# The last block's input projection: feature tiles in pairs with seven products, the token-major part and the recurrence in the same stage

## The chip, the cores and the metric

One core of one Trainium2 chip. The time is that of the device for one launch, in microseconds (us); most executions of one kernel agree within 0.3%. Engines: TensorE (PE, matmuls; PEld its weight loads), VectorE (DVE), ScalarE (ACT), GpSimd (POOL), SyncE (SP). PE and ACT and DVE also reach PSUM, the memory that matmuls write; all reach SBUF.

## What is computed

A model of two blocks on a sequence of 2048 vectors of 1024. The first block (two layers of attention, convolution and Fourier mixing) is not touched. The second is, cut to its projection and to the recurrence that the change moves:

```python
h = rmsnorm(x, norm_w) * (1.0 + scale) + shift
u = h @ w_in
a_x, a_g, hg_q, hg_f, hg_i, hg_g, ssd_z, ssd_xbc, ssd_dt = split(u, ...)
xa = causal_conv(a_x, lru_conv_w, lru_conv_b)                # 4 taps
ya = rg_lru(xa, ...) * silu(a_g)                             # 512 wide
log_f, k_in = log(sigmoid(hg_f)), sigmoid(-hg_f)             # with lower bounds
xbc = silu(causal_conv(ssd_xbc, ssd_conv_w, ssd_conv_b))     # 1536 wide
...
def rg_lru(x, wa, ba, wx, bx, lam):
    r, i = sigmoid(x @ wa + ba), sigmoid(x @ wx + bx)        # by heads
    log_a = -8 * r * softplus(-lam)
    b = sqrt(-expm1(2 * log_a)) * (i * x)
    return scan of h[t] = exp(log_a)[t] * h[t-1] + b[t]
```

The projection has 41 tiles of 128 features (4 of a_x and 12 of ssd_xbc with a convolution, 4 of hg_f with logarithm and a running sum in chunks, 20 with a silu or gate, 1 of ssd_dt) and 512 features of hg_i, which the mixers want with tokens on the partitions.

## The kernel before, in words

Matmuls are in fp32r; for full accuracy each factor is split into a head (a rounded copy, ACT) and a rest (what is left of it, a subtraction), and each product is three matmuls: head by head, rest by head, head by rest (`PARTS`, line 288). A tile of 128 features by 512 tokens over 1024 inputs is so 3 x 8 matmuls of 128x128 by 128x512.

Stages follow each other; a stage ends with a barrier of all engines. The two that the change replaces:

- `project` (line 291, here under the name in_2): h stands in SBUF whole, [128, 2, 8, 2048], head and rest, made at the start (scale on DVE, head with the shift on ACT at L470, rest on DVE). Then 41 feature tiles of 2048 tokens each: SP loads 512 KB of weights (L414), ACT makes their head (L463, 128x1024), POOL their rest (L615), PE runs 96 matmuls (L436 for the first two tiles, L450 for the others) into one of two PSUM buffers of a tile, and ACT empties it. A convolved tile has four taps on DVE (L546, L549, 128x2048), a decay tile three activations on ACT and a chain with a scan on DVE (L556 to L564). All stores are issued by POOL (L625 to L629), behind its subtractions.

```python
for c in range(NCH):
    for n, (i, j) in enumerate(PARTS):
        for k in range(KT):
            mm = nc.tensor.matmul(ps[:, q, c * W:(c + 1) * W], wp[:, q, i, k], h[:, j, k, c * W:(c + 1) * W],
```

- `tokens_lru` (line 1835, under the name hi_2): hg_i as 16 token tiles (L1909, 24 matmuls each), and between them the recurrence RG-LRU in 8 units of one 128-wide tile and half of the sequence: two gate products on PE in fp32 (L1898), sigmoids, Tanh, Exp, Square and Sqrt on ACT (L1942 to L1955), products and the scan on DVE (L1997 to L2009). Its input is read back from where the projection stored it.

Then `mixers` (L2036) and `project_out`. The order of the work is written out by hand in each engine's program; engines wait for each other by semaphores, and each engine and each DMA queue works in the order written. In both stages the functions on ACT, DVE and POOL run tile by tile.

Of the kernel before, what the change touches and what calls it, by code (L numbers as in the profile page):

```python
# [16 lines left out]
F32 = mybir.dt.float32  # L17
# [3 lines left out]
ALU = mybir.AluOpType  # L21
# [1813 lines left out]
def tokens_lru(nc, name, h, N, w, NW, out, x_d, wa_d, ba_d, wx_d, bx_d, lam_d, gate_d, out_d):  # L1835
# [3 lines left out]


    NT, LT = N // P, LW // P
    HN = N // 2
    U = 2 * LT
    PER = NT // U
    with Stage(nc, name) as s:
        wt, wp = s.sb("w", [P, 2, NW]), s.sb("wp", [P, 2, KT, NW], F32R)
        ob = s.sb("ob", [P, 2, NW])
        A, R, I, T = (s.sb(n, [P, 2, HN]) for n in ("A", "R", "I", "T"))
        wa, wx, par = s.sb("wa", [P, LT, P]), s.sb("wx", [P, LT, P]), s.sb("par", [P, 3, LT])
        dec, z, carry = s.sb("dec", [P, 2, LT]), s.sb("z", [P, 6, LT]), s.sb("carry", [P, 1])  # L1850
# [12 lines left out]
        def _(sp):
            for dst, src in ((wa, wa_d), (wx, wx_d)):
                sp.dma_start(dst[:], src).then_inc(const_in, 16)
            for i, v in enumerate((ba_d, bx_d, lam_d)):
                sp.dma_start(par[:, i], v).then_inc(const_in, 16)
            for k in range(KT):
                wait(sp, parted, k - 1)
                sp.dma_start(wt[:, k % 2], w[:, k]).then_inc(w_in[k % 2], 16)  # L1870
            for t in range(NT):
                sp.wait_ge(emptied, t + 1)
                sp.dma_start(out[t], ob[:, t % 2]).then_inc(stored[t % 2], 16)
            for q in range(2):
                sp.wait_ge(stored[q], 16 * (NT // 2))

        @block.gpsimd
        def _(pool):
            for u in range(2):
                pool.dma_start(A[:, u], x_d[0, :, cols(u)]).then_inc(x_in[u], 16)  # L1880
            for u in range(U):
                pool.wait_ge(multiplied, u + 1)
                pool.dma_start(I[:, u % 2], gate_d[u // 2, :, cols(u)]).then_inc(g_in[u % 2], 16)
                pool.wait_ge(scanned, u + 1)
                pool.dma_start(out_d[u // 2, :, cols(u)], T[:, u % 2]).then_inc(lru_out[u % 2], 16)
                if u + 2 < U:
                    pool.dma_start(A[:, u % 2], x_d[(u + 2) // 2, :, cols(u)]).then_inc(x_in[u % 2], 16)
            for q in range(2):
                pool.wait_ge(lru_out[q], 16 * (U // 2))

        @block.tensor
        def _(pe):
            def unit(u):
                pe.wait_ge(x_in[u % 2], 16 * (u // 2 + 1))
                wait(pe, sig, 2 * u)
                for half, wg in enumerate((wa, wx)):
                    for c in range(HN // CH):
                        mm = nc.tensor.matmul(psG[:, half, c * CH:(c + 1) * CH], wg[:, u // 2], A[:, u % 2, c * CH:(c + 1) * CH],  # L1898
                                              start=True, stop=True)
                mm.then_inc(gates, 1)  # L1900

            def token(t):
                if t >= 4:
                    pe.wait_ge(emptied, t - 3)
                for n, (i, j) in enumerate(PARTS):
                    for k in range(KT):
                        if t == 0 and n < 2:
                            pe.wait_ge((led, parted)[n], k + 1)
                        mm = nc.tensor.matmul(ps[:, t % 4, :NW], h[:, j, k, t * P:(t + 1) * P], wp[:, i, k],  # L1909
                                              start=(n + k == 0), stop=(n == 2 and k == KT - 1))  # L1910
                mm.then_inc(mm_done, 1)

            pe.wait_ge(const_in, 16 * 5)
            for u in range(U):
                unit(u)
                for t in range(u * PER, (u + 1) * PER):
                    token(t)

        @block.scalar
        def _(act):  # L1920
            def empty(t):
                act.wait_ge(mm_done, t + 1)
                if t >= 2:
                    act.wait_ge(stored[t % 2], 16 * (t // 2))
# [10 lines left out]
            for k in range(KT):  # L1935
                head(k)
# [1086 lines left out]
```

## Time and profile before

| | |
|---|---|
| three runs | 4535.79, 4541.79 and 4542.97 us, median 4541.79 |
| profiled execution | 4536.25 us, its span 4534.6 us |
| granted clock of PE, mean over the span | 0.936 |
| busy share of the span | PE 87%, DVE 55%, ACT 35%, POOL 24% |
| first load of `project` in_2 | 2550.86 us |
| first load of the mixers | 3642.94 us |

The first row is the metric, from runs without a profile; the profiled execution has a time of its own, beside the span from its first to its last instruction, on which the starts of all rows are counted. The clock is a share of 2.4 GHz. Lines (L450) are those of the kernel before; in the part on the change, of the changed kernel.

### The profile page before, as it was taken

The numbers are of one execution on the slowest core, as the hardware profiler recorded it, in microseconds if no ns is written. First come the engines' busy times: TensorE is split into PE (matmuls) and PEld (weight loads), VectorE is DVE, ScalarE is ACT, GpSimd is POOL, SyncE is SP. The second block draws the span as 40 slices with busy tenths as digits, with TensorE's granted clock in tenths as the row PEclk, the third lists the DMA queues.
The fourth block names the chain that finished last, engine by engine and source line by source line (L and its number), as shares of the span: only waits on it lengthen the run. The fifth ranks groups of instructions, "written<-read, shape, count | busy, mean of one in ns | idle before, by whom it ended". The sixth has DMA issues, their size and how long they took to land. (4 is left out here: it accounts for less than half of the span.)

```text
span 4534.6 us, 51807 instructions
## 1 busy us (share of the span) xinstructions
PE 3932.5 (87%) x19448; PEld 3243.2 (72%) x19448; DVE 2488.9 (55%) x3379; ACT 1576.4 (35%) x2589; POOL 1070.6 (24%) x879
## 2 busy tenths in 40 slices
PE   4659998798796999879889799999997968886998
PEld 2548886687575888768657588878885757775886
DVE  2645943687375594378736643330000479995564
ACT  3331102676222110267522212231111755554331
POOL 1421110121111111012111111111110046664454
PEclk7779999899997999989999899999998989998999
DMA  6341122422474112232245421131111356554453
GB/s 236 106 164 56 70 79 88 100 64 83 142 248 142 59 70 79 89 100 66 83 154 205 170 84 70 70 144 70 77 75 65 127 153 151 148 140 162 177 193 114
DMA packets 315762, 529.50 MB, mean 117 GB/s; under 512 B 26790, under 2 KB 203686, under 8 KB 299592
## 3 DMA queue, kind: packets, MB, share of 16 engines
q1 hardware_dynamic: 277002, 353.97, 25.0%
q0 software_dynamic: 38544, 172.69, 10.2%
q8 instruction: 131, 2.15, 0.2%
q14 instruction: 85, 0.70, 0.1%
HBM read 373.57 MB, written 153.00 MB: 116 GB/s over the span
## 5 line engine op out<-in xcount | busy, mean ns | idle before, releaser
L450 PE MATMUL in_ps<-h,in_wp 128*128 128x512 f32 x6624 | 1508.4, 390 | 10.0 <-POOL in_wp L615 10.0
L450 PEld LDWEIGHTS in_ps<-h,in_wp 128*128 128x128 f32 x6624 | 1247.2, 188 | 270.9 <-POOL in_wp L615 11.6
L1714 PE MATMUL out_ps<-out_y,out_wp 128*128 128x512 f32 x2976 | 689.2, 393 | 33.1 <-ACT out_y L1569 25.9
L1714 PEld LDWEIGHTS out_ps<-out_y,out_wp 128*128 128x128 f32 x2976 | 562.0, 189 | 159.7 <-issue 31.8
L585 DVE SCALAR_TENSOR_TENSOR cy<-cu,in_cw,cy 128x2048 f32<-128x2048 f32 x120 | 314.5, 2621 | 4.3
L898 PE MATMUL att_O<-att_pT,att_vs 128*128 128x512 f32 x960 | 302.1, 423 | 0.0
L513 ACT ACTIVATE in_ob<-in_ps 128x2048 f32<-128x2048 f32 x37 | 69.7, 1884 | 664.0 <-PE in_ps L450 664.0
L1631 POOL TENSOR_TENSOR out_wp<-out_w,out_wp 128x2048 fp32r<-128x2048 f32 (+1 forms) x48 | 192.5, 4010 | 412.6 <-ACT out_wp L1562 412.4
L615 POOL TENSOR_TENSOR in_wp<-in_w,in_wp 128x1024 fp32r<-128x1024 f32 x75 | 201.4, 2687 | 284.4 <-ACT in_wp L463 249.7
L1022 DVE TENSOR_TENSOR att_pT<-att_T,att_pT 128x512 fp32r<-128x512 f32 x320 | 219.5, 686 | 73.4 <-ACT att_pT L951 65.1
L1977 DVE TENSOR_SCALAR hi_z<-hi_z 128x4 f32<-128x4 f32 x1 | 0.2, 172 | 463.6 <-ACT hi_z L1934 463.6
L1001 DVE CUSTOM_DVE_ANT_0 att_S<-att_S,att_mk,att_nsink 128x640 f32<-128x640 f32 x256 | 227.0, 887 | 8.0 <-PE att_S L878 7.7
L951 ACT ACTIVATE att_pT<-att_T 128x512 fp32r<-128x512 f32 x320 | 190.3, 595 | 89.0 <-PE att_T L886 88.8
L940 ACT ACTIVATE att_prob<-att_S,att_nm 128x640 f32<-128x640 f32 x256 | 203.7, 796 | 49.6 <-DVE att_nm L1001 44.7
L463 ACT ACTIVATE in_wp<-in_w 128x1024 fp32r<-128x1024 f32 x75 | 79.3, 1057 | 371.2 <-ACTq L481 226.1
L436 PE MATMUL in_ps<-h,in_wp 128*128 128x512 f32 x576 | 144.0, 414 | 63.9 <-ACT h L470 63.9
L886 PE MATMUL att_T<-att_ident,att_prob 128*128 128x128 f32 x1280 | 193.4, 274 | 0.0
L436 PEld LDWEIGHTS in_ps<-h,in_wp 128*128 128x128 f32 x576 | 113.4, 198 | 94.5 <-ACT in_wp L463 65.1
L832 POOL TENSOR_TENSOR att_qs<-att_qf,att_qs 64x512 fp32r<-64x512 f32 x64 | 82.2, 1285 | 384.6 <-ACT att_qs L933 384.6
L629 POOL DMA_DIRECT2D gates<-in_ob x36 | 20.6, 573 | 630.2 <-ACTq L516 630.2
L898 PEld LDWEIGHTS att_O<-att_pT,att_vs 128*128 128x128 f32 x960 | 157.2, 190 | 14.9 <-DVE att_pT L1022 0.9
L886 PEld LDWEIGHTS att_T<-att_ident,att_prob 128*128 128x128 f32 x1280 | 152.3, 141 | 10.9 <-DVE att_pT L1022 0.4
(485 smaller groups left out, 6209.3 us busy)
## 6 DMA issues: line engine op xcount, KB each, us to landing
in_w<-in_w_in SPq DMA_DIRECT2D x75, 512.0 KB, 3.3
gates<-in_ob POOLq DMA_DIRECT2D x36, 1024.0 KB, 4.2
out_w<-in_w_out SPq DMA_DIRECT2D x32, 1024.0 KB, 4.8
out_mw<-in_w_ada_rows SPq DMA_DIRECT2D x48, 512.0 KB, 3.6
att_qf<-q SPq DMA_DIRECT2D x64, 256.0 KB, 4.3
out_yr<-y SPq DMA_DIRECT2D x16, 1024.0 KB, 7.0
x<-out_x POOLq DMA_DIRECT2D x64, 256.0 KB, 3.8
out_yr<-y SPq DMA_DIRECT2D x32, 512.0 KB, 5.6
```

What stands on the lines that cost most here:

```text
L436: mm = nc.tensor.matmul(ps[:, q, cc], wp[:, q, i, k], h[:, j, k, cc], start=(n + k == 0), stop=(n == 2 and k == KT - 1))
L450: mm = nc.tensor.matmul(ps[:, q, c * W:(c + 1) * W], wp[:, q, i, k], h[:, j, k, c * W:(c + 1) * W], start=(n + k == 0), stop=(n == 2 and k ...
L585: stt(y[:, t], u[:, t, k:k + N], cw31[:, t, k:k + 1], y[:, t], ALU.mult, ALU.add).then_inc(tapped, 1)
L615: pool.tensor_tensor(wp[:, q, 1], wt[:, q], wp[:, q, 0].bitcast(F32), ALU.subtract).then_inc(parted, 1)
L886: tr = nc.tensor.transpose(psT[:, n % 2, j * P:(j + 1) * P], prob[:, b % 2, 2 * j + g, kt * P:(kt + 1) * P], ident[:])
L898: mm = nc.tensor.matmul(psO[:, b % 2], vs[:, at, part, g * HD:g * HD + P], pT[:, r, side], start=(u + n == 0), stop=(u == U - 1 and n == 2))
L940: nc.scalar.activation(prob[:, b % 2, hh], psS[:, n % 2, S0:S0 + NK], ACT.Exp, bias=nm[:, b % 2, hh:hh + 1], scale=-1.0, accum_out=den[:, ...
L951: nc.scalar.activation(pT[:, m % 4, 0], psT[:, n % 2], ACT.Copy).then_inc(led, 1)
L1001: nc.vector.tensor_tensor_reduce(out=S, in0=S, in1=m, scale=1.0, scalar=nsink[:, 1, hh:hh + 1], op0=ALU.add, op1=ALU.min, accum_out=nm[:, ...
L1022: tt(pT[:, m % 4, 1], psT[:, n % 2], pT[:, m % 4, 0].bitcast(F32), ALU.subtract).then_inc(freed, 1)
L1631: pool.tensor_tensor(wp[:, u % NW, 1], wt[:, u % 2], wp[:, u % NW, 0].bitcast(F32), ALU.subtract).then_inc(parted, 1)
L1714: mm = nc.tensor.matmul(ps[:, u % NB, :W], wp[:, u % NW, a, k], y[:, c % 2, b, k], start=(i + k == 0), stop=(i == 2 and k == KY - 1))
```

## The change

`project` in_2 and `tokens_lru` become one stage, `project_lru` (lines 1835 to 2645 of the changed kernel). What it does otherwise:

- **Seven products.** The sequence is worked in two halves of 1024 tokens. Two feature tiles by two times 512 tokens, over inputs in two groups of 512, are a 2x2 by 2x2 product, done with seven products of blocks and sums of blocks in place of eight. Each is 3 x 4 matmuls of 128x128 by 128x512. There are 22 pairs and one single tile (dt, two plain products of 24) in each half. Of each weight pair, DVE makes four sums of 128x512 (`sums`, L2437 to L2442); of the columns of x, POOL makes 16 sums and differences per half (`difference`, L2111 to L2121). Head and rest are made of each of the seven factors: 128x512 on ACT (`head`, L2232) and POOL (`rest`, L2103), in a ring of four, three ahead of PE. `sums` waits until POOL has made the sixth rest of the pair before.
- **Adding up.** Products land in three PSUM banks per pair; ACT copies the first (L2252) and empties one (L2266), DVE adds the others (`second` L2462, `fourth` L2467 and L2469, `upper` L2478, `lower` L2484, 128x512 with an input in PSUM). PE waits for `second` before product 3 (the fourth) of a pair, for the copy before product 4, for `fourth` before 5 and 6.
- **Order.** Plain pairs and convolved or decay pairs alternate (`KINDS`). Taps and decay sums on DVE are done in the pairs that follow, in two parts, between the additions.
- **hg_i** is projected feature-major too, as two pairs per half, and turned by 64 transposes on PE and a copy on ACT.
- **The recurrence** of one tile and half stands inside a plain pair (its two gate products, before products 4 and 6) and the convolved pair behind it (the rest). Its input and its gate are loaded back by SP.
- All loads and stores are issued by SP; POOL issues none. Weights are loaded once per half.

```diff
-            project(nc, "in_2", h, SEQ, t["w_in_2"], [("conv", 4, ax, 1.0), ("conv_silu", 12, xbc, 1.0), ("decay", 4, (hk, hcum, hkc), 1.0),
-                                                      (ACT.Silu, 20, gates, 1.0), (ACT.Copy, 1, dt, 1.0)],
...
-            tokens_lru(nc, "hi_2", h, SEQ, t["w_hi_2"], HW, hi, ax, t["lru_wa_2"], t["lru_ba_2"], t["lru_wx_2"], t["lru_bx_2"],
...
+        project_lru(nc, "in_2", t["w_in_2"], (xT, row12, gain2[:, :, 0], mod2[:, 0:KT, 0]), (t["taps_2"], t["tap_bias_2"]),
...
+    KINDS = ["silu", "conv"] * 2 + ["silu", "conv_silu"] * 4 + ["silu", "decay"] * 2 + ["silu", "conv_silu"] * 2 + ["single"] + ["hi"] * 2
+    SINGLE, LRU0, LT = 20, 4, LW // P
+    RING, AHEAD, NOB = 4, 3, 4
...
+            return (a[:, lo], S[:, 1], b[:, lo], S[:, 0], a[:, hi], S[:, 2], b[:, hi])[n]
...
+        @block.gpsimd
...
+            for g in range(AHEAD):
+                rest(g)
+            difference(0, 2)
+            difference(0, 1)
+            for i in range(NU):
...
+                for n in range(7 if pair(i) else 2):
+                    rest(base(i) + n + AHEAD)
+                    if v == 0 and n == 0:
+                        difference(p, 3)
+                        difference(p, 6)
...
+            def product(i, n):
+                g = base(i) + n
+                if n == 0:
+                    wait(pe, emptied, i - 1)
+                elif n == 1 and i >= 2:
+                    pe.wait_ge(combined, combos(i - 1))
+                elif n == 3:
+                    pe.wait_ge(combined, combos(i) + 1)
+                elif n == 4:
+                    pe.wait_ge(copied, i + 1)
+                elif n >= 5:
+                    pe.wait_ge(combined, combos(i) + n - 3)
+                times(i, n, n, BANK[n], n < 3, g).then_inc(prod, 1)
...
+                for n in range(7):
+                    if n == 1:
+                        first_product(i)
+                    head(base(i) + n + AHEAD)
+                    if n == 1 and before == "silu":
+                        silus(i - 1)
+                    if n == 1 and before == "decay":
+                        sigmoids(i - 1)
+                    if before == "decay" and n in (1, 3):
+                        softplus(i - 1, n // 2, 0)
+                        softplus(i - 1, n // 2, 1)
...
+                    if kind(i - 2) == "conv_silu" and n == 3:
+                        conv_silu(i - 2, 1)
...
+                    if lru_of(i, 1) is not None and n == 0:
+                        gate_sigmoids(lru_of(i, 1), 1)
+                    if lru_of(i, 1) is not None and n == 2:
+                        decays(lru_of(i, 1))
+                    if lru_of(i, 1) is not None and n == 5:
+                        root(lru_of(i, 1))
...
+                if i:
+                    before = i - 1 if pair(i - 1) else i - 2
+                    dve.wait_ge(parted, base(before) + 6)
+                tt(S[:, 0], b[:, lo], b[:, hi], add).then_inc(summed, 1)
...
+                if i and pair(i - 1):
+                    lower(i - 1)
...
+                if kind(i - 2) == "decay":
+                    decay_sum(i - 2, 1)
...
+                if convs:
+                    tap(i - 1, 0, 0)
+                    tap(i - 1, 0, 1)
+                second(i)
...
+                if i + 1 < NU:
+                    sums(i + 1)
...
+                fourth(i)
...
+                upper(i)
...
+                if lru_of(i, 1) is not None:
+                    scan(lru_of(i, 1))
```

**DVE, the recurrence.** Before, in the token-major part (hi_T, hi_A, hi_I, hi_R hold a half of one tile), one unit:

```order
L1997 TENSOR_TENSOR hi_I<-hi_I,hi_A 128x1024
L1999 SCALAR_TENSOR_TENSOR hi_T<-hi_A,hi_T 128x1024
L2001 TENSOR_TENSOR hi_T<-hi_T,hi_I 128x1024
L2005 SCALAR_TENSOR_TENSOR hi_A<-hi_R,hi_T 128x1024
L2007 COPY hi_carry<-hi_A 128x1
L2009 TENSOR_TENSOR hi_T<-hi_A,hi_I 128x1024
```

Now, from `double` (L2557) of a unit to `second` (L2462) of the next pair; in_ov is the buffer that holds what is convolved and the recurrence, in_ps the products in PSUM, L2566 the scan, L2507 and L2493 two taps:

```order
L2557 SCALAR_TENSOR_TENSOR in_ov<-in_ov 128x1024
L2478 TENSOR_TENSOR in_ov<-in_p,in_ps 128x512
L2562 TENSOR_TENSOR in_ov<-in_ov 128x1024
L2566 SCALAR_TENSOR_TENSOR in_ov<-in_ov 128x1024
L2568 COPY in_carry<-in_ov 128x1
L2570 TENSOR_TENSOR in_ov<-in_ov,in_rb 128x1024
L2484 TENSOR_TENSOR in_ov<-in_ov,in_ps 128x512
L2507 TENSOR_SCALAR in_ob<-in_ov,in_cw,in_cb 128x1024
L2493 SCALAR_TENSOR_TENSOR in_ob<-in_ov,in_cw,in_ob 128x1024
L2462 TENSOR_TENSOR in_ob<-in_p,in_ps 128x512
```

The unit now stands between the additions on which PE's products wait; before, only its own next unit waited for it.

**ACT, the same recurrence.** Before, one unit in the token-major part:

```order
L1942 ACT_TABLE_LOAD
L1942 ACTIVATE hi_R<-hi_G,hi_par 128x1024
L1943 ACTIVATE hi_I<-hi_G,hi_par 128x1024
L1947 ACTIVATE hi_T<-hi_R,hi_dec 128x1024
L1948 ACT_TABLE_LOAD
L1948 ACTIVATE hi_R<-hi_R,hi_dec 128x1024
L1951 ACTIVATE hi_A<-hi_R 128x1024
L1955 ACT_TABLE_LOAD
L1955 ACTIVATE hi_T<-hi_T 128x1024
```

Now, in the convolved pair, from a head (L2232) through Tanh, Exp and Square to the root (L2324):

```order
L2232 ACTIVATE in_wp<-in_S 128x512
L2316 ACTIVATE in_ov<-in_ov,in_dec 128x1024
L2317 ACT_TABLE_LOAD
L2317 ACTIVATE in_ov<-in_ov,in_dec 128x1024
L2320 ACTIVATE in_ov<-in_ov 128x1024
L2232 ACTIVATE in_wp<-in_w 128x512
L2281 ACT_TABLE_LOAD
L2281 ACTIVATE in_ob<-in_ob 128x1024
L2232 ACTIVATE in_wp<-in_w 128x512
L2232 ACTIVATE in_wp<-in_S 128x512
L2324 ACT_TABLE_LOAD
L2324 ACTIVATE in_ov<-in_ov 128x1024
```

The heads of PE's next products and the silu of a convolved tile (L2281), with its table, now stand between Square and root.

**POOL, the start of the stage.** Before, three subtractions stand ahead of the first stores:

```order
L615 TENSOR_TENSOR in_wp<-in_w,in_wp 128x1024 x3
L629 DMA ax<-in_ob 128x2048 x2
...
L615 TENSOR_TENSOR in_wp<-in_w,in_wp 128x1024
L629 DMA ax<-in_ob 128x2048
```

Now (in_w and in_S the weights and their sums, in_ov the columns of x):

```order
L2103 TENSOR_TENSOR in_wp<-in_w,in_wp 128x512
L2103 TENSOR_TENSOR in_wp<-in_S,in_wp 128x512
L2103 TENSOR_TENSOR in_wp<-in_w,in_wp 128x512
L2111 TENSOR_TENSOR in_ov<-in_ov 128x512 x4
L2115 TENSOR_TENSOR in_ov<-in_ov 128x512 x4
L2103 TENSOR_TENSOR in_wp<-in_S,in_wp 128x512
L2118 TENSOR_TENSOR in_ov<-in_ov 128x512 x4
L2121 TENSOR_TENSOR in_ov<-in_ov 128x512 x4
L2103 TENSOR_TENSOR in_wp<-in_w,in_wp 128x512
```

The 16 differences of columns stand among the rests of the first pair, and the stores are gone from this queue.

## Rows read from the trace of the kernel before

**Rows 1.** The page: span, and busy time of each engine.

```profile
span 4534.6 us, 51807 instructions
...
PE 3932.5 (87%) x19448; PEld 3243.2 (72%) x19448; DVE 2488.9 (55%) x3379; ACT 1576.4 (35%) x2589; POOL 1070.6 (24%) x879
```

**Rows 2.** Timeline of SyncE: start us, us, line, transfer; the stage's two ends.

```profile
2550.86 0.32 SPq L411 DMA_DIRECT2D in_reset<-row  x1
...
3642.94 0.37 SPq L2128 DMA_DIRECT2D mix_cum<-hcum  x1
```

**Rows 3.** Timeline of PE, 2560 to 3640; in brackets the idle time before, and releaser.

```profile
2565.58 47.89 PE L436 MATMUL in_ps<-h,in_wp 128*128 128x512 f32 x192 [26.55 <-ACT h L470]
...
2613.30 348.32 PE L450 MATMUL in_ps<-h,in_wp 128*128 128x512 f32 x1536
...
2966.31 46.58 PE L450 MATMUL in_ps<-h,in_wp 128*128 128x512 f32 x192 [4.69 <-POOL in_wp L615]
...
3017.49 460.03 PE L450 MATMUL in_ps<-h,in_wp 128*128 128x512 f32 x2016 [4.60 <-POOL in_wp L615]
...
3498.67 3.78 PE L1898 MATMUL hi_G<-hi_A,hi_wa 128*128 128x512 f32 x4 [21.15 <-DMA hi_par<-in_lru_lambda]
...
3532.67 11.46 PE L1909 MATMUL hi_ps<-hi_wp,h 128*128 128x512 f32 x48
...
3618.63 11.46 PE L1909 MATMUL hi_ps<-hi_wp,h 128*128 128x512 f32 x48
```

**Rows 4.** Windows: us, busy PE, PEld, DVE, ACT, POOL, granted clock, DMA share, GB/s.

```profile
3200.00:3400.00 200.00, 200.00 (x884) 165.68 (x883) 0.00 (x0) 26.49 (x18) 27.39 (x19) 1.00 0.19 75
...
2966.00:2972.00 6.00, 5.69 (x13) 4.46 (x14) 0.00 (x0) 5.95 (x5) 0.26 (x1) 0.50 1.02 363
...
2552.00:2560.00 8.00, 0.00 (x0) 0.00 (x0) 1.58 (x3) 0.00 (x0) 0.00 (x0) 0.50 1.00 381
```

**Rows 5.** Timeline of DVE and POOL at 415 us, all inputs in SBUF.

```profile
414.90 2.35 DVE L585 SCALAR_TENSOR_TENSOR cy<-cu,in_cw,cy 128x2048 f32<-128x2048 f32 x1
...
415.01 4.51 POOL L615 TENSOR_TENSOR in_wp<-in_w,in_wp 128x1024 fp32r<-128x1024 f32 x1 [19.37 <-ACT in_wp L463]
...
417.29 4.37 DVE L585 SCALAR_TENSOR_TENSOR cy<-cu,in_cw,cy 128x2048 f32<-128x2048 f32 x1
```

**Rows 6.** Timeline of POOL and DVE at 1230 us, one DVE input in PSUM.

```profile
1229.66 2.40 POOL L1631 TENSOR_TENSOR out_wp<-out_w,out_wp 128x1024 fp32r<-128x1024 f32 x1
...
1230.04 0.75 DVE L1749 SCALAR_TENSOR_TENSOR out_x<-out_ps,mod,out_x 128x512 f32<-128x512 f32 x1 [2.28 <-PE out_ps L1714]
```

**Rows 7.** Groups by line and shape, 2540 to 3660, last 3660 to 4140: busy, mean ns.

```profile
L549 DVE SCALAR_TENSOR_TENSOR in_ob<-in_ub,in_cw,in_ob 128x2048 f32<-128x2048 f32 x48 | 112.9, 2351 | 5.0 <-DVE in_ob L546 0.3 <-DVE in_ob L549 0.2
...
L546 DVE TENSOR_SCALAR in_ob<-in_ub,in_cw,in_cb 128x2048 f32<-128x2048 f32 x16 | 21.9, 1372 | 183.9 <-ACT in_ub L505 183.9
...
L2005 DVE TENSOR_TENSOR_SCAN hi_A<-hi_R,hi_T 128x1024 f32<-128x1024 f32 x8 | 18.3, 2291 | 0.3
...
L1999 DVE SCALAR_TENSOR_TENSOR hi_T<-hi_A,hi_T 128x1024 f32<-128x1024 f32 x8 | 9.8, 1226 | 25.6 <-ACT hi_A L1951 25.6
...
L1992 DVE TENSOR_TENSOR hi_wp<-hi_w,hi_wp 128x512 fp32r<-128x512 f32 x8 | 5.3, 688 | 8.7 <-ACT hi_wp L1929 8.7
...
L1929 ACT ACTIVATE hi_wp<-hi_w 128x512 fp32r<-128x512 f32 x8 | 4.9, 626 | 13.6 <-DMA hi_w<-in_w_hi 13.6
...
L1925 ACT ACTIVATE hi_ob<-hi_ps 128x512 f32<-128x512 f32 x16 | 9.2, 584 | 1.6 <-DMA hi<-hi_ob 1.6
...
L1942 ACT ACT_TABLE_LOAD x8 | 10.3, 1283 | 0.1
...
L1955 ACT ACTIVATE hi_T<-hi_T 128x1024 f32<-128x1024 f32 x8 | 8.5, 1060 | 0.1
...
L2215 POOL TENSOR_TENSOR mix_X<-mix_X,mix_q 128x512 f32<-128x512 f32 x16 | 20.4, 1272 | 4.0 <-ACT mix_X L2283 4.0
```

**Rows 8.** Timeline of PE in the mixers: four transposes.

```profile
3676.63 0.60 PE L2600 MATMUL mix_psK<-mix_ident,mix_X 128*128 128x128 f32 x4
```

More of the change, by code:

```diff
@@ L1891, in _ @@
         @block.tensor
         def _(pe):
[L1893 to L1917, printed above, removed]
+            pe.wait_ge(eye, 2)
+            def times(i, n, m, bank, first, g):
+                p, v = divmod(i, V)
+                for part, (a, b) in enumerate(PARTS):
+                    if part < 2:
+                        pe.wait_ge((led, parted)[part], g + 1)
+                    for k in range(KH):
+                        if v == 0 and part == 0:
+                            pe.wait_ge(hled, 28 * p + 4 * PLACE[n] + k + 1)
+                        if v == 0 and part == 2:
+                            pe.wait_ge(hparted, 28 * p + 4 * PLACE[n] + k + 1)
+                        mm = nc.tensor.matmul(ps[:, i % 2, bank], wp[:, g % RING, a, k], h[:, n, b, k],
+                                              start=(first and part + k == 0), stop=(part == 2 and k == KH - 1), skip_group_check=True)
+                return mm
@@ L1919, in _ @@
+            for i in range(NU):
+                if not pair(i):
+                    single(i)
+                    continue
+                for n in range(7):
+                    if kind(i - 1) == "hi" and n in (1, 3):
+                        turn(i - 1, n // 2)
+                    if lru_of(i, 0) is not None and n in (4, 6):
+                        gates(lru_of(i, 0), (n - 4) // 2)
+                    product(i, n)
+            for a in range(2):
+                turn(NU - 1, a)
         @block.scalar
@@ new lines, in root, with move @@
+            def root(u):
+                act.wait_ge(doubled, u + 1)
+                nc.scalar.activation(T, T, ACT.Sqrt).then_inc(rooted, 1)
+            def move(i, a):
+                p, v = divmod(i, V)
+                m = 8 * p + 4 * (v - SINGLE - 1) + 2 * a
+                act.wait_ge(turned, m + 2)
+                for n in range(2):
+                    ins = nc.scalar.copy(ob[:, tile(i, a) % NOB, n * CH:(n + 1) * CH], psG[:, n]).then_inc(moved, 1)
+                act.wait_ge(moved, m + 2)
+                act.sem_inc(ready, 1)
```

721 lines of the change are left out of this document (600 added, 121 removed).

## The prediction, made before the changed kernel was run

> **What bounds the kernel now.** I read the page's first lines, then the stage that the change replaces, then what its new operations cost one by one. Over the whole span PE is busy 87% and DVE 55% [rows 1]. The change touches one stage only. SyncE issues its first load at 2550.86 and the first load of the mixers at 3642.94 [rows 2]: the stage takes 1092.1 us. Inside it the rows of PE [rows 3] show hardly a gap: 1536 matmuls in 348.32 us, so 0.2267 us each, with an idle time of 4.69 us before one group and 4.60 before another. Those two are the decay tiles. The first matmul comes 14.7 us after the first load, 21.15 us are idle before the gate matmuls of the token-major part, and from the last matmul (3618.63 + 11.46 = 3630.1) to the mixers 12.85 us pass. A unit of that part (four gate matmuls and 48 others) is repeated every 14.33 us (85.96 for six); 48 × 0.2267 = 10.9 of it are matmuls, so the gates cost 3.45. The plain stretch from 3200 to 3400 [rows 4] is PE alone: 200.00 of 200 us, DVE nothing, POOL 27.39. So PE sets the time here, and the engines beside it have room. An idle time of PE costs more than itself: after the 4.69 us the granted clock is 0.50 (1.2 of 2.4 GHz) from 2966 to 2972 [rows 4], and 192 matmuls take 46.58 us [rows 3] in place of 43.5, 3 us more.
>
> **Whether DVE and POOL can work side by side** decides the change, since it loads both. At 414.90 DVE begins an operation with two inputs in SBUF (2.35 us); POOL's subtraction is issued 0.11 later and takes 4.51 us, and DVE's next, issued at 417.29 while POOL is at work, takes 4.37 [rows 5]. Each is shown about 2.2 us too long: one waits until the other is through. With an input in PSUM this isn't so: DVE's 0.75 us at 1230.04 lies wholly inside a POOL operation of 2.40, and neither is longer than alone [rows 6]. I call the first kind locked work: POOL's subtractions and DVE's operations on SBUF add up.
>
> The Trainium skill, "SBUF — State Buffer", section "SBUF: two separate sides", says that the port pair which DVE and GpSimd share goes to one of them for a whole instruction when DVE has two SBUF inputs, and that the other blocks. Rows 5 agree. The page makes no exception for a scan, while no row here has a scan beside a POOL operation; by the rows alone the scan might be free, and the sum below would then be about 12 us less, 1109. I count it as locked.
>
> **Durations** [rows 7]. DVE on 128x512 0.69, scalar_tensor_tensor on 128x1024 1.23, a scan 2.29; a tap on 128x2048 2.35 and its first 1.37, so for 1024 columns 1.2 and 0.7. ACT: head 0.63, 128x512 out of PSUM 0.58, 128x1024 1.06, table load 1.28. POOL on 128x512 1.27. DVE with a PSUM input 0.75 [rows 6].
>
> **The sum, part by part** (each half of the sequence has 22 pairs and one single tile).
>
> 1. Matmuls. Removed: 3936 and 384, at 0.2267. Added: 2 × (22 × 84 + 48) = 3792. That is 528 fewer, 120 us. A product is 12 × 0.2267 = 2.72 us, a pair of tiles 19.05. Behind the first pair 3708 remain: **841 us**. Gate matmuls move: 8 × 3.45 = **28**. The 64 transposes cost between 64 × 0.057 (a quarter of a matmul's columns) = 3.6 and 16 × 0.60 = 9.6 [rows 8]; I take **6**.
>
> 2. Start, to the end of the first pair. Weights (1 MB), row (0.5 MB) and the first four columns of x (2 MB) arrive at 381 GB/s [rows 4] in 9.2 us. Then locked work: 8 scales at 1.23, 28 rests at 0.69, 16 differences at 1.27, 7 weight rests at 1.27, four sums at 0.69: 9.8 + 19.3 + 20.3 + 8.9 + 2.8 = 61. Every product needs its column's head, difference and rest, and the differences stand in POOL's queue ahead of weight rests, so nearly all lies on the path: 70, and 5 for the last product and the handing over: **75**. Ends: 70, and 90 if the heads on ACT are late too. (Before: 14.7 and 47.9 for 192 matmuls.)
>
> 3. The recurrence. It moves into a convolved pair. ACT there does, from the pair's first product to the root: 7 heads less one (6 × 0.63), the two gate sigmoids, the copy and two silus out of 512 columns (5 × 0.58), the 1024-wide silu, Tanh, Exp, Square, the convolved silu and the root (6 × 1.06), five table loads (5 × 1.28): 19.5 us, with no wait of note, so the root is ready at 19.5. DVE's queue then holds product, scan, product with the gate (1.23 + 2.29 + 1.23), lower (0.75), two taps (0.7 + 1.2) and only then `second` of the next pair (0.75): 8.2 us, to 27.7. Product 3 of that pair waits for `second` and is due at 19.05 + 3 × 2.72 = 27.2. So it is 0.5 late with nothing between. POOL wants a subtraction every 2.72 us and the lock gives it its turn between two DVE operations; four of them (5.1 us) put `second` at 32.8: 5.6 late, and 3 for the clock, 8.6. Six units: 52. The first unit of each half has no convolved silu with its table load ahead of it (2.3 less): 3.3 late, less than the 4.6 for which a row shows the clock fall, so no 3: 7. Together **59**; ends 8 × 0.5 = 4 and 8 × 11 = 88.
>
> 4. The decay pairs. In the pair behind one, ACT does the sigmoids, Abs and Exp of 1024 columns between the heads for products 4 and 5 of the pair (2.12 + 1.06 + 1.06, two loads): the head of product 5 ends at 11.5, POOL's rest of it at 12.8. DVE's `sums` for the next pair wait for that sixth subtraction, and `fourth` stands behind them: 12.8 + 2.8 + one subtraction + 0.75 = 17.6, while product 5 is due at 13.6: 4.0, and 3. In the pair after it `decay_sum` of the second tile stands ahead of `second`: from 17.6 the queue holds 14.2 us of DVE work and about five subtractions, some of them beside PSUM operations, so about 36.6 against 31.2 (27.2 with the first wait of 4): 5.4, and 3. 15.4 × 4 pairs = **62**; ends 0 and 90. The two stops before, 4.6 and 3 each, go with the old stage.
>
> 5. Other pairs. Locked work of a convolved pair: 7 × 1.27 + 2.8 + 2 × 4.3 of taps = 20.3 against 19.05; 1.2 in each of six that have no recurrence beside them: **7**. A plain pair has 11.7 of 19.05 and costs nothing: PE covers it. In a pair behind a plain one the three silus come ahead of the head for product 5, whose rest ends at 9.4; `sums` and one subtraction bring `fourth` to 14.2 for 13.6. I take 0; ends 0 and 3.1 each (with two more subtractions between).
>
> 6. Change of halves. Two pairs of PE (38.1) carry 28 rests, 16 differences, 14 weight rests, 8 sums, 2 scales: 65 of locked work. 27 over, 3 for the clock: **30**; ends 10 and 45.
>
> 7. Tail: as before, **13**.
>
> DMA: weights are now read twice, 1 MB per 19 us, 55 GB/s against 381 [rows 4]; they lie beside PE, loaded two pairs ahead. Stores move from POOL's queue to SyncE's, which waits in order; a conv tile is stored two pairs before the recurrence reads it back, so the loads behind it are not late. At nothing, and a microsecond per pair if that cover goes.
>
> Sum: 75 + 841 + 28 + 6 + 59 + 62 + 7 + 30 + 13 = **1121**, 29 more than 1092. The profiled execution took 4536.25 us, 5.5 under the median of the runs shown (4541.79): 4565 by it, **4570** as a median. The 120 us of matmuls and the 21 us ahead of the token-major part's gates are given back as stops of PE.
>
> **Rivals.** *B, faster.* POOL's subtractions run ahead into DVE's PSUM operations and idle times (the ring holds four products, heads three ahead), so that hardly any stands between the root and `second`. It decides at one point: whether `second` of the pair behind a recurrence ends within 8.2 us of that pair's first matmul. Then the waits shrink to a third: 70 + 841 + 28 + 6 + 20 + 20 + 0 + 20 + 13 = 1018, 74 less: 4468. For it: plain pairs leave POOL and DVE over 7 us free. Against it: ACT's 19.5 us alone make the root late.
> *C, the clock stays up.* The stops are short or hold gate matmuls and transposes, and PE is not slowed behind them: 15 × 3 = 45 off, 1076: 4526. For it: the stop in each 14.33-us unit holds gates, and shows no slow matmuls behind; against: 2966 to 2972.
> *D, plain pairs stop too.* Twenty pairs behind plain ones lose 3.1: 62 more, 1183: 4633. For it: the margin of 14.2 to 13.6; against: idle DVE there.
> With no stop at all (70 + 841 + 28 + 6 + 13 = 958) it would be 4407; DVE's chain of 27.7 to 27.2 speaks against that.
>
> **How the numbers follow.** Forecast A 0.54, with 4535 to 4610 as its own range from the ends of items 3 and 4; B 0.26, C 0.09, D 0.11. From A down to B and up to D the range is 4460 to 4640. A change under 0.2% (9 us) can't be told from none by measurement here: 4533 to 4551 is the same. Faster 0.34 (B, two thirds of C, a little of A), same 0.10 (A's lower end and the rest of C), slower 0.56.
>
> **What would show it.** Right: a stage of about 1120 us; PE idle 5 to 6 us before product 3 of pairs behind a recurrence, released by DVE; 4 to 6 us twice behind each decay; about 50 us more than before ahead of the second pair; POOL's subtractions and DVE's SBUF operations shown longer than 1.27 and 1.23 where they meet. Wrong: such stops under 2 us (B), a clock of 1.0 behind them (C), stops in the pairs behind plain ones (D), or a stage under 1080.

## The result, and the profile after

The changed kernel takes 4534.84 us, the median of 20 runs (4523.98 to 4540.04); the kernel before, timed beside it in 20 runs, 4539.52 (4531.73 to 4550.85). The ratio is 0.9985, 95% interval 0.9979 to 0.9992: 0.15% faster, below the 0.2% that was set as no change. Forecast was 4570, slower. The profiled execution has 4537.35 us; the page after, first its span and busy times:

```profile
span 4535.7 us, 52422 instructions
...
PE 3860.7 (85%) x18984; PEld 3174.4 (70%) x18984; DVE 2927.5 (65%) x3891; ACT 1807.0 (40%) x3069; POOL 1479.8 (33%) x1111
```

PE has 464 matmuls fewer (528 products less, 64 transposes more), and DVE and POOL are busy 439 and 409 us longer than in [rows 1]; the span is 1.1 us longer. SyncE's first load of the stage and of the mixers (timeline, start us):

```profile
2564.18 0.38 SPq L1997 DMA_DIRECT2D in_w<-in_w_in  x1
...
3644.73 0.36 SPq L2764 DMA_DIRECT2D mix_cum<-hcum  x1
```

The stage is 1080.6 us long, after 1092.1 [rows 2], not 1121. It begins 13.3 later than in the profile of before, but this start wanders: two more executions of the kernel before begin it at 2559.68 and 2555.73, and one more of the changed kernel at 2557.74 (the last experiment has what follows from that). So a stage is compared here by its length, which repeats within 1.5 us, and the kernel by its medians.

PE's timeline in the stage, to be held against [rows 3] (start us, busy us, count, and in brackets the idle time before the group and who ended it):

```profile
2582.79 3.97 PE L2155 MATMUL in_ps<-in_h,in_wp 128*128 128x512 f32 x8 [30.44 <-ACT in_h L2246]
...
2629.92 20.75 PE L2155 MATMUL in_ps<-in_h,in_wp 128*128 128x512 f32 x84 [9.61 <-DVE in_ob L2467]
...
2651.86 54.70 PE L2155 MATMUL in_ps<-in_h,in_wp 128*128 128x512 f32 x240 [1.19 <-DVE in_ov L2467]
...
2748.27 4.61 PE L2155 MATMUL in_ps<-in_h,in_wp 128*128 128x512 f32 x12 [1.83 <-DVE in_ob L2462]
...
2760.81 1.96 PE L2190 MATMUL in_G<-in_ov 128*128 128x512 f32 x4 [0.76 <-ACT in_ov L2309]
...
2796.10 4.61 PE L2155 MATMUL in_ps<-in_h,in_wp 128*128 128x512 f32 x12 [3.37 <-DVE in_ob L2462]
...
2891.74 45.41 PE L2155 MATMUL in_ps<-in_h,in_wp 128*128 128x512 f32 x192 [3.35 <-DVE in_ob L2462]
...
2940.40 15.40 PE L2155 MATMUL in_ps<-in_h,in_wp 128*128 128x512 f32 x60 [3.25 <-DVE in_ob L2467]
...
2959.29 26.38 PE L2155 MATMUL in_ps<-in_h,in_wp 128*128 128x512 f32 x108 [3.49 <-DVE in_ov L2462]
...
2988.91 16.66 PE L2155 MATMUL in_ps<-in_h,in_wp 128*128 128x512 f32 x60 [3.25 <-DVE in_ob L2467]
...
3007.31 68.29 PE L2155 MATMUL in_ps<-in_h,in_wp 128*128 128x512 f32 x300 [1.74 <-DVE in_ov L2462]
...
3111.53 11.33 PE L2155 MATMUL in_ps<-in_h,in_wp 128*128 128x512 f32 x36 [6.32 <-DVE in_ob L2467]
...
3150.64 75.90 PE L2155 MATMUL in_ps<-in_h,in_wp 128*128 128x512 f32 x324 [7.78 <-DVE in_ob L2467]
...
3268.90 3.04 PE L2155 MATMUL in_ps<-in_h,in_wp 128*128 128x512 f32 x12 [2.50 <-DVE in_ob L2462]
...
3316.73 5.49 PE L2155 MATMUL in_ps<-in_h,in_wp 128*128 128x512 f32 x12 [4.94 <-DVE in_ob L2462]
...
3637.68 1.06 PE L2204 MATMUL in_G<-in_ident,in_ob 128*128 128x128 f32 x8 [0.77 <-ACT in_ob L2331]
```

Where [rows 3] had two stops in 912 us, a stop now stands every 18 to 51 us around the recurrences and the decay pairs, nearly always released by DVE: by `second` (L2462) before the fourth product of pairs behind a recurrence (1.83, then 3.35 to 3.37 three times, and 2.50, then 4.93 to 4.94 three times in the second half), by L2467 and L2462 behind decay pairs (3.25, 3.49, 3.25, 1.74, and much the same in the second half). Behind most stops the matmuls themselves are slow: 12 take 4.61 where 12 × 0.2267 = 2.72. The granted clock shows it (windows; the columns of [rows 4]):

```profile
2843.90:2848.50 4.60, 4.57 (x13) 3.62 (x14) 4.09 (x5) 0.00 (x0) 0.51 (x1) 0.63 0.84 289
...
2940.40:2946.00 5.60, 5.60 (x18) 4.53 (x19) 5.53 (x4) 4.40 (x6) 3.51 (x3) 0.71 0.48 181
```

0.63 and 0.71 there, where the stretch before has 1.00.

Read term by term, with a pair of 84 matmuls at 19.04 wherever nothing stops it (the terms add up to 1078.5, 2 short of the stage):

| term | forecast | in the trace after |
|---|---|---|
| start, to the end of the first pair | 75 | 72.7 (2564.18 to 2636.9) |
| 3708 matmuls | 841 | 840.6 |
| gates | 28 | 35.2: 1.7 and 2.7 more per unit, of the latter 0.76 a wait for ACT |
| behind recurrences | 59 | 44: 29.2 idle, 15 of slow matmuls |
| behind decays | 62 | 39: 23.9 idle, about 15 of slow matmuls |
| other pairs | 7 | 2 |
| change of halves, transposes included | 30 + about 5 | 33 |
| tail, with the last pair's transposes | 13 + 1 | 12 |

### The profile page after: what moved, and what is told of

Same layout as the page of the kernel before. It is cut to its first block and busy times, and to the rows that moved or that the text cites. A ratio compares the mean times of both kernels' runs of the same rounds, so it can differ in the third digit from the quotient of the medians.

```text
span 4535.7 us, 52422 instructions
## 1 busy us (share of the span) xinstructions
PE 3860.7 (85%) x18984; PEld 3174.4 (70%) x18984; DVE 2927.5 (65%) x3891; ACT 1807.0 (40%) x3069; POOL 1479.8 (33%) x1111
## 5 line engine op out<-in xcount | busy, mean ns | idle before, releaser
L2155 PE MATMUL in_ps<-in_h,in_wp 128*128 128x512 f32 x3792 | 920.0, 405 | 122.9 <-ACT in_h L2246 40.3
L2155 PEld LDWEIGHTS in_ps<-in_h,in_wp 128*128 128x128 f32 x3792 | 737.5, 195 | 301.1 <-issue 47.4
L450 PE MATMUL in_ps<-h,in_wp 128*128 128x512 f32 x2880 | 653.4, 389 | 0.7 <-POOL in_wp L615 0.7
L450 PEld LDWEIGHTS in_ps<-h,in_wp 128*128 128x128 f32 x2880 | 540.5, 188 | 113.5 <-POOL in_wp L615 1.5
L2103 POOL TENSOR_TENSOR in_wp<-in_w,in_wp 128x512 fp32r<-128x512 f32 x180 | 286.9, 1595 | 282.4 <-ACT in_wp L2232 282.2
L2103 POOL TENSOR_TENSOR in_wp<-in_S,in_wp 128x512 fp32r<-128x512 f32 x132 | 211.0, 1598 | 216.5 <-ACT in_wp L2232 216.5
L2232 ACT ACTIVATE in_wp<-in_w 128x512 fp32r<-128x512 f32 x180 | 113.1, 629 | 244.5 <-PE in_ps L2155 231.9
L615 POOL TENSOR_TENSOR in_wp<-in_w,in_wp 128x1024 fp32r<-128x1024 f32 x34 | 102.8, 3026 | 223.3 <-ACT in_wp L463 207.7
L1595 ACT ACTIVATE out_ps<-out_x 128x512 f32<-128x512 f32 x96 | 57.4, 598 | 289.7 <-DVE out_x L1749 289.7
L1562 ACT ACTIVATE out_wp<-out_w 128x2048 fp32r<-128x2048 f32 (+1 forms) x48 | 78.0, 1624 | 224.4 <-PE out_ps L1714 129.7
```

Of the source, the lines that this page charges most:

```text
L2103: tt(wp[:, g % RING, 1], weight(g), wp[:, g % RING, 0].bitcast(F32), ALU.subtract).then_inc(parted, 1)
L2155: mm = nc.tensor.matmul(ps[:, i % 2, bank], wp[:, g % RING, a, k], h[:, n, b, k], start=(first and part + k == 0), stop=(part == 2 and k = ...
```

## The experiments

All are edits of the changed kernel; the ratio is to the kernel before, timed beside it on the same chip. "Stage" is SyncE's first load to the mixers' first, as above, in the profiled execution (1080.6 for the change).

**The root earlier.** ScalarE makes the root behind the fifth head of the pair, and the convolved silu that stood ahead of it behind the last.

```diff
-                    if kind(i - 2) == "conv_silu" and n == 3:
+                    if kind(i - 2) == "conv_silu" and n == (3 if lru_of(i, 1) is None else 6):
...
-                    if lru_of(i, 1) is not None and n == 5:
+                    if lru_of(i, 1) is not None and n == 4:
                         root(lru_of(i, 1))
```

> In the pairs with a recurrence the root stands one head earlier on ScalarE and the convolved silu of the pair before the last, with its table load, behind it. Theory (the root, then the DVE queue up to `second`, decide): the root comes at about 17.2 in place of 19.4 us after the pair's first product, so the six stops before product 3 shrink by 2.1 each (3.5 to 1.4 in the first half, 5.1 to 3.0 in the second) and the slow matmuls behind them by a microsecond each: about 17 us less, 4518. Rival (the lock fills what is freed, since POOL's subtractions don't wait for the root): stops as before, 4535.

4520.21 us, ratio 0.9945 (0.9928 to 0.9961), stage 1067.6. Timelines of PE and ACT (the pair begun at 2803.61, its root, and the fourth products behind a unit of the first and of the second half):

```profile
2803.61 18.75 PE L2155 MATMUL in_ps<-in_h,in_wp 128*128 128x512 f32 x82
...
2819.76 1.06 ACT L2324 ACTIVATE in_ov<-in_ov 128x1024 f32<-128x1024 f32 x1 [0.67 <-DVE in_ov L2557]
...
2832.14 3.06 PE L2155 MATMUL in_ps<-in_h,in_wp 128*128 128x512 f32 x12 [1.16 <-DVE in_ob L2462]
...
3350.79 5.49 PE L2155 MATMUL in_ps<-in_h,in_wp 128*128 128x512 f32 x12 [3.80 <-DVE in_ob L2462]
```

The root ends 17.2 after the pair's first matmul, as expected, and the stop shrinks by the same 2.2, from 3.37 to 1.16, and the slow matmuls go with it (3.06 for 12, granted clock 1.00). In the second half it shrinks by half of that only, 4.94 to 3.80: there the freed time is in part filled, as the rival had it for all (the second tap takes 2.35 with a subtraction beside it, 1.28 before). And the stops before product 3 behind the decays of the first half grow, from 3.49 and 1.74 to 5.02 and 3.37; why was not settled. So the stage gains 13.0, not 17.

**The heads behind decays.** Abs and Exp of the first tile stand behind the head for product 5.

```diff
-                    if before == "decay" and n in (1, 3):
-                        softplus(i - 1, n // 2, 0)
-                        softplus(i - 1, n // 2, 1)
+                    if before == "decay" and n in (2, 3):
+                        softplus(i - 1, n - 2, 0)
+                        softplus(i - 1, n - 2, 1)
```

> In the pair behind a decay pair the head for product 5 is made ahead of Abs and Exp. Theory (`sums` wait for POOL's sixth subtraction, which waits for that head): the four stops before product 5, 3.4 and about 2 of slow clock each, 20 in all, go; the decay chain on DVE starts 3.4 earlier while the due time of the next product 3 comes 5 earlier, so the second stops grow by up to 1.6 each: together 12 to 18 us less, about 4520. Rival (the sums wait for the load of the next weights, not for the head): no change, 4535.

4521.02 us, ratio 0.9952 (0.9935 to 0.9969), stage 1069.5. PE behind the first decay pair:

```profile
2938.33 7.55 PE L2155 MATMUL in_ps<-in_h,in_wp 128*128 128x512 f32 x32 [0.43 <-POOL in_wp L2103]
...
2950.15 33.70 PE L2155 MATMUL in_ps<-in_h,in_wp 128*128 128x512 f32 x136 [4.27 <-DVE in_ov L2462]
```

The first stop is gone (0.43 is left, for a rest), the second is 4.27 after 3.49: as the theory had it. The stage gains 11.1, a little less than the 12 to 18 expected.

**The second tile's sum behind `second`.**

```diff
-                if kind(i - 2) == "decay":
-                    decay_sum(i - 2, 1)
...
                 second(i)
+                if kind(i - 2) == "decay":
+                    decay_sum(i - 2, 1)
...
+                    if a:
+                        dve.wait_ge(logf, 6 * decay_no(i - 2) + 5)
```

> The running sum of a decay pair's second tile stands behind `second` of the pair after the next, not ahead of it. Theory (the scan stands in the queue on which product 3 waits): the second stops (3.6, 3.9, 1.9 and 2.0, with some 4 of slow clock, 15 in all) go, but the 3.5 to 4.5 us of the sum now stand ahead of `sums` and `fourth`, and half of it may come back before product 5: 6 to 15 us less, about 4525. Rival (the decay chain is late by its start, and the last additions are late anyhow): within 3 us of 4535.

4541.54 us, ratio 0.9991 (0.9982 to 1.0001), stage 1087.5: 7 us longer by the stage. By the ratio it is 3 us slower than the change (0.9985), with intervals that overlap; the 6 to 15 less of the theory are not there by either. PE behind the first decay pair:

```profile
2937.20 20.96 PE L2155 MATMUL in_ps<-in_h,in_wp 128*128 128x512 f32 x84 [3.25 <-DVE in_ob L2470]
...
2962.28 22.02 PE L2155 MATMUL in_ps<-in_h,in_wp 128*128 128x512 f32 x84 [4.12 <-DVE in_ov L2470]
```

The stop of 3.49 before product 3 is gone, and one of 4.12 stands before product 5 of the same pair (released by `fourth`, here L2470): the sum now stands ahead of `sums` and `fourth`, and all of it comes back there, with a slow clock behind each.

**Nearly no rests on POOL.** Leaves out all but 128x8 of each rest of weights from the fifth product on.

```diff
+                if g < RING:
                     tt(wp[:, g % RING, 1], weight(g), wp[:, g % RING, 0].bitcast(F32), ALU.subtract).then_inc(parted, 1)
+                else:
+                    tt(wp[:, g % RING, 1, 0, 0:8], weight(g)[:, 0, 0:8], wp[:, g % RING, 0, 0, 0:8].bitcast(F32), ALU.subtract).then_inc(parted, 1)
```

> Leaves out nearly all of the weights' rests: POOL subtracts 128x8 in place of 128x512 for all but the first four products, with the same waits. Lock theory: with nothing of POOL between root and `second` the stops before product 3 behind a recurrence fall from 3.5 and 5.1 to 0.5 and 1.5, the first stop behind decays from 3.4 to about 1.5, those at the change of halves by half; the stage gets 50 to 70 us shorter. Rival (ScalarE's root alone makes `second` late): stops before product 3 stay at 3 or more and the stage is at most 20 us shorter.

4447.32 us in one run, stage 990.3: 90 us shorter than the change's, more than expected, since the slow matmuls went with the stops. PE, and one scan on DVE:

```profile
2828.34 3.02 PE L2158 MATMUL in_ps<-in_h,in_wp 128*128 128x512 f32 x12 [0.41 <-DVE in_ob L2465]
...
2871.64 43.85 PE L2158 MATMUL in_ps<-in_h,in_wp 128*128 128x512 f32 x192 [0.41 <-DVE in_ob L2465]
...
2916.59 13.89 PE L2158 MATMUL in_ps<-in_h,in_wp 128*128 128x512 f32 x60 [1.10 <-DVE in_ob L2470]
```

```profile
2821.31 2.29 DVE L2569 TENSOR_TENSOR_SCAN in_ov<-in_ov 128x1024 f32<-128x1024 f32 x1
```

Behind recurrences 0.41 is left of 3.37 (the sum had 0.5 for a chain with nothing between), 0.68 of 4.94 in the second half, behind decays 1.10 of 3.25; the scan takes 2.29 again, and 12 matmuls 3.02. DVE is busy 583 us in the stage with the same 733 operations for which it was shown 725 before: 142 us of its busy time were waits beside POOL. So with the root where it is, the stops are made of POOL's subtractions; the root sets where the chain begins, as the first experiment shows.

**Three edits together**: the first two, and the second tile's sum behind `fourth` in place of ahead of `second`.

```diff
                 fourth(i)
+                if kind(i - 2) == "decay":
+                    decay_sum(i - 2, 1)
```

> The earlier root, the earlier head behind decays, and the running sum of a decay pair's second tile placed behind `fourth` of its pair in place of ahead of `second`. Theory (each stop is set by its place in a queue and by the lock, and they add): 17 and 16 less by the first two; the sum behind `fourth` has nothing waiting for it before the pair's last addition, so the second stops behind decays (some 5 us each with the clock, 4 of them) go too: about 45 us less than the change, 4490 to 4500. Rival (as when it stood behind `second`: what is moved comes back as a stop one product later): 4515 or more.

4498.20 us, ratio 0.9912 (0.9896 to 0.9928), stage 1043.0. Of the stops behind decays one of 2.55 is left in each pair after the next, before product 5:

```profile
2943.05 27.30 PE L2155 MATMUL in_ps<-in_h,in_wp 128*128 128x512 f32 x112 [2.55 <-DVE in_ov L2470]
```

The stage gains 37.6, where the first two edits alone gave 13.0 and 11.1. The third was not run alone, so that the gains add, as expected, is not shown by itself; and the sum still isn't free.

**The rests on DVE.** In the kernel of the run before, `rest` moves from POOL's program to DVE's, one between each two steps of it (POOL keeps the column differences, with waits of their own for each other); Abs, Exp and Ln of the second decay tile stand one head later on ACT.

```diff
-                    rest(base(i) + n + AHEAD)
...
+                rest(base(i) + 4)
                 second(i)
+                rest(base(i) + 5)
...
+                rest(base(i) + 6)
                 fourth(i)
...
+                rest(base(i) + 8)
                 upper(i)
```

> All rests of weights on DVE (0.69 us each) and none on POOL, with the edits of the run before. Lock theory: DVE and POOL hold each other up by turns, so 156 subtractions of 1.27 us per half taken off POOL and put as 0.69 on DVE leave DVE about 800 of 890 us busy but with no waits for the lock; stops behind recurrences under 1 us, start and change of halves each 5 us shorter: 4460 to 4490. Rival (DVE is then in the way itself: rests stand in its queue behind additions that wait for PE, and PE waits for rests): 4520 or more, with POOL's place in PE's waits taken by DVE.

4474.84 us, ratio 0.9853 (0.9838 to 0.9868), stage 1021.3: 22 shorter than the run before. PE in one unit of the first half:

```profile
2766.76 13.94 PE L2148 MATMUL in_ps<-in_h,in_wp 128*128 128x512 f32 x60 [1.27 <-DVE in_ov L2469]
...
2782.10 3.04 PE L2148 MATMUL in_ps<-in_h,in_wp 128*128 128x512 f32 x12 [1.41 <-DVE in_ob L2464]
```

The stops behind recurrences are not under 1 us, as was expected: before product 3 they are 1.41 to 1.46 in the first half (1.02 to 1.16 in the run before) and 1.70 to 1.73 in the second (2.62 to 3.80), and stops of 0.81 to 1.27 before product 5 of the convolved pair are new; but 12 matmuls take no more than 3.06 behind any of them. Behind decays one of 1.71 per pair is left, where it was 0.43 and 2.55. What two engines did in turns takes less time on one, though the later Abs, Exp and Ln were not run apart from it.

**All on DVE**: the 16 column differences per half too, in the same places of its queue. POOL does nothing in the stage.

```diff
+            column_rests(0, 0)
+            difference(0, 2)
+            difference(0, 1)
...
+                    difference(p, 3)
                     column_rests(p, 3)
```

> As the run before, with the 16 sums and differences of columns per half on DVE too (POOL then does nothing in the stage). Lock theory: 16 operations of 1.27 us that alternate with DVE's become 16 of 0.69 in DVE's own queue: the start and the change of halves get 5 to 9 us shorter each, the rest of the stage stays: 4458 to 4468. Rival (the start waits for ScalarE's heads of columns, or DVE in one queue can't overlap what two engines did): no better than 4475.

4465.63 us, ratio 0.9827 (0.9814 to 0.9841), stage 1011.0, 10 shorter; the first pair ends 63.4 after the first load in place of 69.4, and the two pairs at the change of halves take 59.8 in place of 64.3.

**Taps behind the additions.**

```diff
-                if convs:
-                    tap(i - 1, 0, 0)
-                    tap(i - 1, 0, 1)
                 rest(base(i) + 4)
                 second(i)
                 rest(base(i) + 5)
+                if convs:
+                    tap(i - 1, 0, 0)
...
-                if convs:
-                    tap(i - 1, 0, 2)
...
-                    tap(i - 1, 0, 3)
+                    for k in range(1, TAPS):
+                        tap(i - 1, 0, k)
                     tap(i - 1, 1, 0)
```

> As the run before, with the first taps of a convolved pair's first tile behind `second` and `sums`, and the others behind `fourth`, in place of ahead of `second` and `sums`. Queue theory (what stands ahead of the addition that PE waits for is the stop): the stops of 1.6 to 1.9 before product 3 (ten) go, and those of 1.0 to 1.4 before product 5 stay or shrink: 12 to 18 us less than the run before. Rival (DVE is full there, so what is moved shows as a stop one product later): within 4 us of the run before.

4450.40 us, ratio 0.9799 (0.9786 to 0.9812), stage 1001.5. The stops before product 3 (eight of 1.42 to 1.73, 12.6 in all) are gone; by the stage this gives 9.5 us, somewhat under what was expected, by the medians 15. What is left in a unit (PE): `fourth` in the convolved pair, and now, four times (0.87 to 1.32, 4.5 in all), the load of the next unit's input, for which PE didn't wait before:

```profile
2763.61 16.66 PE L2114 MATMUL in_ps<-in_h,in_wp 128*128 128x512 f32 x72 [1.27 <-DVE in_ov L2455]
...
2781.14 1.98 PE L2149 MATMUL in_G<-in_ov 128*128 128x512 f32 x4 [0.87 <-DMA in_ov<-ax]
```

This kernel beats both: 92 us under the kernel before on the same chip (4542.57), and some 84 under the change (4534.84), 79 by the stage. Not tried: two convolved pairs in a row, since they share one buffer for what is convolved.

**How far a stage wanders.** The kernel before twice and the changed one once more, with no edit.

> The kernel before, unchanged, to see how far its stages wander from one execution to the next. Theory (the first profile of it was a quick one in the stages that the change leaves alone, which are the same instructions): the stage begins at 2554 to 2562 in place of 2550.86 and is 1090 to 1094 us long. Rival (the changed kernel slows the stages ahead of its own): it begins again at 2549 to 2552.

> The changed kernel again. Theory: its stage is 1079 to 1083 us long and begins anywhere from 2554 to 2565. Rival (the earlier stages are slower with it): it begins at 2560 or later, 8 or more behind the kernel before in the same call.

> A third execution of the kernel before, as in the first of this call: theory 2554 to 2562, rival 2549 to 2552.

The kernel before: the stage begins at 2559.68 and 2555.73 and is 1090.7 and 1090.9 long. The changed one: 2557.74 and 1081.4. So the change is worth 10 us in its stage (1091.2 to 1081.0, means of three and two), and the parts ahead of it differ by up to 14 us among the profiles, with the same instructions. The medians are only 4.7 apart. Behind the stage all five of these profiles take the same (890.97 to 893.24 from the mixers' first load to the end), so the other 5 us would have to be lost ahead of it: the stage begins at 2556.18 to 2564.93, 2560.2 on average, in the ten profiles of the changed kernel and its edits, and at 2555.4 on average in the three of the kernel before. Whether the changed kernel makes the earlier stages slower, or three profiles are too few, is not shown.

## Why the prediction was wrong

**The mechanism was right.** The chain from the root to `second` in the trace after: first matmuls of a convolved pair (2813.20), of the pair behind it (2832.24) and of a convolved pair of the second half (counted from there on), then the root on ACT, then DVE, then POOL.

```profile
2813.20 18.98 PE L2155 MATMUL in_ps<-in_h,in_wp 128*128 128x512 f32 x83
...
2832.24 8.10 PE L2155 MATMUL in_ps<-in_h,in_wp 128*128 128x512 f32 x35
...
3334.93 15.35 PE L2155 MATMUL in_ps<-in_h,in_wp 128*128 128x512 f32 x67
```

```profile
2831.58 1.06 ACT L2324 ACTIVATE in_ov<-in_ov 128x1024 f32<-128x1024 f32 x1
```

```profile
2832.68 1.22 DVE L2562 TENSOR_TENSOR in_ov<-in_ov 128x1024 f32<-128x1024 f32 x1 [2.27 <-ACT in_ov L2324]
...
2833.94 3.26 DVE L2566 TENSOR_TENSOR_SCAN in_ov<-in_ov 128x1024 f32<-128x1024 f32 x1
...
2837.43 1.95 DVE L2570 TENSOR_TENSOR in_ov<-in_ov,in_rb 128x1024 f32<-128x1024 f32 x1
...
2839.29 0.67 DVE L2484 TENSOR_TENSOR in_ov<-in_ov,in_ps 128x512 f32<-128x512 f32 x1
...
2839.89 1.19 DVE L2507 TENSOR_SCALAR in_ob<-in_ov,in_cw,in_cb 128x1024 f32<-128x1024 f32 x1
...
2841.11 2.17 DVE L2493 SCALAR_TENSOR_TENSOR in_ob<-in_ov,in_cw,in_ob 128x1024 f32<-128x1024 f32 x1
...
2843.20 0.67 DVE L2462 TENSOR_TENSOR in_ob<-in_p,in_ps 128x512 f32<-128x512 f32 x1
```

```profile
2833.73 1.33 POOL L2103 TENSOR_TENSOR in_wp<-in_w,in_wp 128x512 fp32r<-128x512 f32 x1 [1.36 <-ACT in_wp L2232]
...
2835.01 3.27 POOL L2103 TENSOR_TENSOR in_wp<-in_S,in_wp 128x512 fp32r<-128x512 f32 x1
...
2838.25 2.28 POOL L2103 TENSOR_TENSOR in_wp<-in_w,in_wp 128x512 fp32r<-128x512 f32 x1
...
2840.49 1.71 POOL L2103 TENSOR_TENSOR in_wp<-in_S,in_wp 128x512 fp32r<-128x512 f32 x1
...
2842.16 2.25 POOL L2103 TENSOR_TENSOR in_wp<-in_w,in_wp 128x512 fp32r<-128x512 f32 x1
```

The root ends at 2832.64, 19.4 after the pair's first matmul: the forecast's 19.5. Then come exactly the operations listed, ending 11.2 later, and POOL's subtractions among them: L2103 at 2835.01 is shown 3.27 long because it waits for the scan, and the scan 3.26 long because it waited for the subtraction before it; with nearly no rests it takes 2.29. So the scan is held by the lock too. The Trainium skill, "SBUF — State Buffer", section "SBUF: two separate sides", has this lock for DVE operations with two SBUF inputs against GpSimd ones that read SBUF; this trace agrees for the scan (3.26 to 2.29).

**The steps that failed** are terms of items 3 and 4 of the sum, two sizes and one omission:
- *"four of them (5.1 us)"*. Five subtractions stand in that chain, but they cost DVE 3.2 us, not 5.1: the scan 0.97, the gate product 0.72, the taps 0.5 and 0.9, each against its length alone. The rest of their time falls on DVE's PSUM addition and on the ends of operations. So `second` is ready 30.7 after the pair's first matmul in the first half, not 32.8. In the second half it is 32.2: there a one-element product and a copy of three columns, not in the sum, each wait for a turn:

```profile
3355.66 1.13 DVE L2565 SCALAR_TENSOR_TENSOR in_ov<-in_ov,in_carry 128x1 f32<-128x1 f32 x1
...
3362.86 0.64 DVE L2502 COPY in_ov<-in_tails 128x3 f32<-128x3 f32 x1
...
3366.48 0.68 DVE L2462 TENSOR_TENSOR in_ob<-in_p,in_ps 128x512 f32<-128x512 f32 x1
```

- *"3 for the clock"* at each of 15 stops, 45 in all. The matmuls behind a stop lost 1.9 in most places, 3.0 in a few and 0.3 in two, some 30 in all behind recurrences and decays, where 14 × 3 = 42 were charged (some 0.3 of each is the end of a group, which stands there without a slow clock too: 13.89 for 60 in the run with nearly no rests). It was taken from one stop of 4.69 [rows 3]; the new ones are mostly shorter.
- *The due time of the second stop behind decays*, 31.2, counted the first stop's wait and left out the slow matmuls that the same sum charged to it. The work was sized well: in the trace the pair behind the first decay pair begins at 2923.39, and `second` of the pair after it is ready 35.8 later, forecast 36.6. But by then it is due later too, at 32.3: 3.5 idle, and 1.8 behind the second decay pair, not 5.4. Of the 23 us by which the decays were over-counted, 17 are this stop's.

With the recurrence (15), the convolved pairs (5) and start, change of halves and tail (6) that is 49; the gates went the other way by 7, and the 2 that the terms of the trace don't cover make it the 40 us between 1121 and 1080.6. The sum stood 29 above the old stage, on 163 us of stops and transposes of which 118 came: enough for the sign. The measured median lies just under the forecast's own range (4535 to 4610) and in what the prediction calls the same (4533 to 4551), to which it gave 0.10.

**By the other parts.** Start (75 to 72.7), matmuls, change of halves and tail were right within 3 us. Rival B's deciding point was not met: `second` ends at 2843.87, 11.6 after the pair's first matmul, not 8.2. Rival C holds in no stop of over 3 us of the rows above, but behind two smaller ones (2.50 and 1.74), where the granted clock stays at 1.00. Rival D: apart from those behind decays, 1.19 is the only stop in a convolved or decay pair behind a plain one. B's time of 4468 was reached only when POOL's work was taken away (4447.32) or moved whole to DVE (4465.63, and 4450.40 with the later taps).

**Where the 120 us went**, then: 35 to the longer start (54 above its matmuls, before 19), 44 to stops behind recurrences, 24 more behind decays (39 to 15), 33 to the change of halves, 8 to the gates; that is 144. On the other side the 21 ahead of the old gate matmuls went, and some 13 in smaller places of the old stages: 10 are left.

## What to carry to other kernels

Fewer products on the bound engine are worth what the engines that prepare them can keep up with. Where DVE and POOL both work on SBUF, add their work up as one engine's: here POOL's 344 operations at 1.27 (437 us) and what DVE did without them (583 in the run with nearly no rests, about 150 of it with a PSUM input), 870 beside some 890 of PE; an operation that is shorter on DVE (0.69 to 1.27) then belonged there, even though DVE was the busier one. An operation in a queue costs by what stands behind it: looking for the addition that PE waits for, and moving what stands ahead of it behind it, gave 13, 11 and 9.5 us of the stage for a few lines each, but not where the next addition in the same pair was late already.

## What the runs showed of the hardware that was not expected

A DVE operation on one element per partition took 1.13 us beside POOL's subtractions, and a copy of three columns 0.64; with nearly no rests on POOL they take 0.22 and 0.16 on average: it is the turn that costs, not the size. A stop of 1.83 and one of 3.37 were followed by the same slow matmuls (4.61 for 12), while behind 1.16 in the first experiment 12 took 3.06. The length of the stop alone doesn't decide it: behind 2.50 in the second half 12 took 3.04, and so in the second execution of the changed kernel (1.84: 4.55, 2.49: 3.02). Why a stop of 3.25 costs 1.8 in one place and 3.0 in another (15.40 and 16.66 for 60, granted clock 0.71 from 2940.40 to 2946.00 and 0.50 from 2988.90 to 2994.00) was not settled.
